# Products with the high weights first within a weight slot, in a split-precision decoder trunk

## The chip, the cores and the metric

The kernel runs on one core of one Trainium2 chip. The metric is the device time of one execution in microseconds, of which the median over several runs is given. Engines are named as in the profile: PE is TensorE, DVE is VectorE, ACT is ScalarE, POOL is GpSimd and SP is SyncE, which issues most loads.

## The reference, cut to what matters

256 positions of width 2048, one layer: a norm, one wide projection into the inputs of three branches (spatial gating, short gated convolution, sparse attention), three output projections that are gated and summed, a last product, a residual and a final norm.

```
h = rmsnorm(x, norm_g)
proj = einsum('bsd,de->bse', h, w_in)            # 2048 x 18512 weights
y_a = spatial_gating(a_u, a_v, a_ws, a_b) * silu(a_z)
y_b = short_gated_conv(b_bg, b_cg, b_x, b_conv) * silu(b_z)
y_c = dsa_attention(c_q, c_k, c_v, i_q, i_k, i_w, rel_bias, topk) * silu(c_z)
m = sigmoid(g_a) * (y_a @ p_a) + sigmoid(g_b) * (y_b @ p_b) + sigmoid(g_c) * (y_c @ p_c)
x = x + m @ w_o
out = rmsnorm(x, final_g)
```

## The kernel before

**Split operands.** Every large product is made from a high and a low part of each operand, in the 32-bit format that TensorE takes in one pass (fp32r): activations `hh` and `hl` (or `yh` and `yl`), weights `wh` and `wl`. A product h w is made of three: high by high, high activation by low weight, low activation by high weight. The fourth, low by low, is left out.

**Slots.** Weights stream through a ring of four slots. A slot holds 256 rows of the weights (ks = 2 blocks of 128) by 512 columns, 512 KB. SP loads it into `raw`. ACT rounds it into `wh` (L509, semaphore `high_split`) once TensorE has used the slot before (`sub_used`). DVE subtracts, `raw - wh`, into `wl` (L754, semaphore `low_split`), and SP may then load `raw` anew.

**Products and chunks.** `product` makes the 12 matmuls of one slot: two token tiles t of 128 positions, two blocks j, three products each, with 512 columns a matmul. The activations are stationary and the weights moving. Eight slots (g = 0 to 7) make one chunk, the projection of all 2048 rows onto 512 columns. The chunks of the projection accumulate in two PSUM banks, `acc[0]` for tile 0 and `acc[1]` for tile 1. There are 36 such chunks (phases 1 to 7), mostly in hardware loops. The output projections (four groups of three branches, four slots each) and the last product (four chunks) use other banks in turn.

**Emptying the banks.** The closing product of a chunk (`last`) signals `tile0_done` after its six matmuls of tile 0, and `sub_used` after those of tile 1. ACT then moves `acc[0]` out (`move`, L519) and counts `evac[0]`; DVE moves `acc[1]` out (`move`, L763) and counts `evac[1]`. The first product of the next chunk (g = 0, with `free=evac`) waits for `free[0]` ahead of its matmuls of tile 0, and for `free[1]` ahead of those of tile 1. Each engine's instructions run in the order in which they are written; waits are on semaphores, written out by hand.

**Around them.** The other work of DVE, ACT and POOL (top-k, softmax, the convolution, transposes) is placed by hand between their splits, and small matmuls (L1246, L1279, L1290, L1319) stand behind g = 1 of some chunks. The last two chunks' ends have forms of their own: in the last chunk the product `close` ends tile 1 early, and four products do tile 0 alone (`tiles=(0,)`). The first product of all is `first_product`, which the change doesn't touch.

Of the kernel before, what the change touches and what calls it, by code (L numbers as in the profile page):

```python
# [22 lines left out]
P = 128  # L23
SEQ = 256
D = 2048
T = SEQ // P
# [64 lines left out]
def trunk(nc, x, norm_g, w_in, a_ws, a_b, b_conv, p_a, p_b, p_c, w_o, rel_bias, final_g,  # L91
# [12 lines left out]
    with ExitStack() as ctx:  # L104
# [3 lines left out]
        def sem(name):  # L108
            return ctx.enter_context(nc.semaphore(name))
# [131 lines left out]
        high_split = sem("high_split")  # L241
        low_split = sem("low_split")
# [887 lines left out]
        def _(pe):  # L1130
            def product(n, slot, g, last, high, low, k0, q, ks=KS, free=None, dst=acc, tiles=range(T), close=False):

                pe.wait_ge(low_split, n + 1)
                w_h, w_l = (w[:, slot].rearrange("p (k c) -> p k c", k=ks) for w in (wh, wl))
                for t in tiles:
                    tok = slice(t * P, (t + 1) * P)
                    if g == 0 and free is not None:
                        pe.wait_ge(free[t], q)
                    for j in range(ks):  # L1140
                        h, l = high[:, k0 + j, tok], low[:, k0 + j, tok]
                        start, stop = g == 0 and j == 0, (last or close and t == 1) and j == ks - 1
                        pe.matmul(dst[t], h, w_h[:, j], start=start, stop=False)  # L1143
                        pe.matmul(dst[t], h, w_l[:, j], start=False, stop=False)  # L1144
                        mm = pe.matmul(dst[t], l, w_h[:, j], start=False, stop=stop)  # L1145
                    if last and t == 0:
                        mm.then_inc(tile0_done, 1)
                if T - 1 in tiles:
                    mm.then_inc(sub_used, 1)

            def transpose(dst, src, order=ident):
                return pe.transpose(dst, src, order[:])  # L1152
# [42 lines left out]
            for g in range(1, SUB):  # L1195
                for j in {1: (2, 3), 2: (4,), 3: (5,), 4: (6,), 5: (7,)}.get(g, ()):
                    transpose_x(j)
                pe.wait_ge(hl_ready, KS * g + KS)
                product(g, g % RING, g, g == SUB - 1, hh, hl, KS * g, 0)

            for k in range(KD):
                n, i = k // KW, k % KW
# [3 lines left out]
                w_h, w_l = (w[:, n, i * IKW:(i + 1) * IKW] for w in (wh, wl))  # L1206
                pe.matmul(ikw_acc, w_h, hh[:, k], start=k == 0, stop=False)  # L1207
                pe.matmul(ikw_acc, w_l, hh[:, k], start=False, stop=False)  # L1208
                mm = pe.matmul(ikw_acc, w_h, hl[:, k], start=False, stop=k == KD - 1)  # L1209
# [9 lines left out]
            for i in range(2):  # L1219
                for j in range(4):  # L1220
                    mm = transpose(bank[2 + i][:, j * P:(j + 1) * P], ws_s[:, (4 * i + j) * P:(4 * i + j + 1) * P])
# [3 lines left out]
            for t in range(T):  # L1225
                mm = pe.transpose(bank[5][:, t * IDX_HEADS:(t + 1) * IDX_HEADS], iw_s[:, t * P:(t + 1) * P],
                                  ident[IDX_DIM:IKW, IDX_DIM:IKW])
            mm.then_inc(iwt_done, 1)

            with pe.Fori(1, 4) as c:  # L1230
                for g in range(SUB):
                    product(SUB1 + SUB * c + g, (SUB1 + g) % RING, g, g == SUB - 1, hh, hl, KS * g, CH1 + c, free=evac)
# [17 lines left out]
            def index_chunk(c, before, after, first=False):  # L1250
                for g in range(SUB):
                    product(SUB2 + SUB * c + g, (SUB1 + g) % RING, g, g == SUB - 1, hh, hl, KS * g, CH2 + c, free=evac)
                    if g == 1 and before:
                        index(c - 1, first)
                    if g == 5 and after:
                        index(c)
# [69 lines left out]
            for c in range(2):  # L1326
                for g in range(SUB):
                    n = SUB * c + g
# [19 lines left out]
            for n in range(2 * SUB):  # L1348
                j, g = paired(n)
# [11 lines left out]
            for i in range(2):  # L1361
                cols, dst = slice(i * SEQ, (i + 1) * SEQ), psum[:, i, 0:SEQ]
                for k in range(RING * KS, KD):
                    slot, j = (SUB1 + k // KS) % RING, k % KS
                    w_h, w_l = (w[:, slot].rearrange("p (k c) -> p k c", k=KS)[:, j, cols] for w in (wh, wl))
                    pe.matmul(dst, hh[:, k, P:], w_h, start=k == RING * KS, stop=False)
                    pe.matmul(dst, hh[:, k, P:], w_l, start=False, stop=False)
                    mm = pe.matmul(dst, hl[:, k, P:], w_h, start=False, stop=k == KD - 1)
# [6 lines left out]
def paired(n):  # L1375

    early = SUB - 2
    return (n // early, n % early) if n < 2 * early else ((n - 2 * early) // 2, early + n % 2)
# [39 lines left out]
```

## Time and profile before

| | us |
|---|---|
| median of 3 runs | 1056.47 (1056.31 to 1056.48) |
| the profiled execution | 1056.67, of which the span is 1054.9 |
| PE busy in the span | 1044.3 (99%) |
| DVE busy | 630.5 (60%) |
| ACT busy | 486.0 (46%) |
| POOL busy | 181.5 (17%) |
| low parts of the weights, L754 | 455.1, 370 of 1.23 |
| high parts of the weights, L509 | 388.9, 370 of 1.05 |

### The profile page before, as it was taken

The page shows a single profiled execution, that of the slowest core. Times are in us where ns is not written, and L with a number is a line of the kernel's source.
Part 4 walks back from the last instruction along what each step waited for, and adds up shares of the span by engine and source line. Part 5 has one row for each costly group of instructions (what it writes and reads, how often), then busy time and mean ns, then how long its engine had stood idle before and what let it go on. Part 6 is the DMA issues. An engine that isn't in the chain of part 4 may idle for free.

```text
span 1054.9 us, 13771 instructions
## 1 busy us (share of the span) xinstructions
PE 1044.3 (99%) x4712; PEld 861.6 (82%) x4712; DVE 630.5 (60%) x783; ACT 486.0 (46%) x561; POOL 181.5 (17%) x271
## 2 busy tenths in 40 slices
PE   9999999999999999999999999999999999999997
PEld 7888888888788888888888888888888888888886
DVE  5644555555576544755666675566666566666455
ACT  7444444444453444444444453343436545544443
POOL 1100121111101400132223231233221001111003
PEclk9999999999999999999999999999999999999999
DMA  9676666666666666677777777788877557778653
GB/s 293 206 212 197 200 200 197 190 192 199 197 181 194 190 193 198 209 227 231 216 216 221 221 210 221 210 234 246 268 216 231 192 196 234 226 262 269 212 193 139
DMA packets 114583, 225.21 MB, mean 213 GB/s; under 512 B 11812, under 2 KB 12368, under 8 KB 114160
## 3 DMA queue, kind: packets, MB, share of 16 engines
q1 hardware_dynamic: 104528, 200.43, 62.5%
q0 software_dynamic: 9840, 23.75, 7.8%
q8 instruction: 21, 0.34, 0.1%
q10 hardware_dynamic: 176, 0.53, 0.1%
q14 instruction: 18, 0.15, 0.0%
HBM read 211.56 MB, written 13.12 MB: 213 GB/s over the span
## 4 chain that ended last, share of the span: by engine, by line
PE 97%; DVE 1%; ACT 1%; DMA 0%; issue 0%; SPq 0%; DVEq 0%; ACTq 0%
PE psum L1143 31%; PE psum L1145 31%; PE psum L1144 31%; PE psum L1152 0%; DMA keep<-x 0%; PE psum L1290 0%; PE psum L1247 0%; DVE wl L754 0%; PE psum L1319 0%; PE psum L1246 0%; PE psum L1181 0%; PE psum L1207 0%; PE psum L1209 0%; PE psum L1208 0%; PE psum L1280 0%
## 5 line engine op out<-in xcount | busy, mean ns | idle before, releaser
L754 DVE TENSOR_TENSOR wl<-raw,wh 128x1024 fp32r<-128x1024 f32 x370 | 455.1, 1231 | 394.3 <-ACT wh L509 393.6
L509 ACT CAST wh<-raw 128x1024 fp32r<-128x1024 f32 x370 | 388.9, 1051 | 535.4 <-PE psum L1145 528.9
L1143 PE MATMUL psum<-wh,hh 128*128 128x512 f32 x1268 | 498.6, 393 | 0.2 <-DVE keep L763 0.2
L1145 PE MATMUL psum<-wh,hl 128*128 128x512 f32 x1268 | 493.8, 389 | 0.0
L1144 PE MATMUL psum<-wl,hh 128*128 128x512 f32 x1268 | 493.6, 389 | 0.0
L1143 PEld LDWEIGHTS psum<-wh,hh 128*128 128x128 f32 x1268 | 238.0, 188 | 53.4 <-issue 2.7
L1145 PEld LDWEIGHTS psum<-wh,hl 128*128 128x128 f32 x1268 | 238.0, 188 | 50.2
L1144 PEld LDWEIGHTS psum<-wl,hh 128*128 128x128 f32 x1268 | 238.1, 188 | 48.9
L1143 PE MATMUL psum<-wh,yh 128*128 128x512 f32 x192 | 74.7, 389 | 0.0
L1144 PE MATMUL psum<-wl,yh 128*128 128x512 f32 x192 | 74.7, 389 | 0.0
L1145 PE MATMUL psum<-wh,yl 128*128 128x512 f32 x192 | 74.7, 389 | 0.0
L381 POOL DMA_DIRECT2D iq_away<-keep x32 | 18.6, 588 | 184.6 <-DVE keep L836 184.3
L1145 PEld LDWEIGHTS psum<-wh,yl 128*128 128x128 f32 x192 | 36.0, 188 | 7.5
L1144 PEld LDWEIGHTS psum<-wl,yh 128*128 128x128 f32 x192 | 36.0, 188 | 7.5
L1143 PEld LDWEIGHTS psum<-wh,yh 128*128 128x128 f32 x192 | 36.0, 188 | 7.4
L381 POOL DMA_DIRECT2D qk_away<-keep x32 | 20.7, 653 | 113.2 <-DVE keep L896 107.4
L381 POOL DMA_DIRECT2D merged_away<-ws_t x16 | 12.6, 792 | 138.9 <-DVE ws_t L1008 138.9
L381 POOL DMA_DIRECT2D cg_away<-early x32 | 20.7, 654 | 88.1 <-DVE early L952 88.1
L381 POOL DMA_DIRECT2D prob_away<-keep x32 | 19.7, 624 | 59.7 <-DVE keep L908 50.2
L763 DVE TENSOR_SCALAR keep<-psum,stats 128x512 f32<-128x512 f32 (+1 forms) x24 | 18.0, 749 | 6.2 <-PE psum L1145 6.2
L502 POOL TENSOR_TENSOR keep<-keep 128x512 f32<-128x512 f32 x7 | 10.1, 1481 | 57.8 <-DMA keep<-final_g 57.8
L519 ACT ACTIVATE keep<-psum,stats 128x512 f32 (+1 forms) x24 | 16.6, 691 | 7.5 <-PE psum L1145 7.5
(176 smaller groups left out, 470.9 us busy)
## 6 DMA issues: line engine op xcount, KB each, us to landing
raw<-w_in SPq DMA_DIRECT2D x288, 512.0 KB, 3.8
raw<-w_o SPq DMA_DIRECT2D x32, 512.0 KB, 3.9
raw<-p_c SPq DMA_DIRECT2D x16, 512.0 KB, 3.8
raw<-p_a SPq DMA_DIRECT2D x16, 512.0 KB, 4.1
raw<-p_b SPq DMA_DIRECT2D x16, 512.0 KB, 4.5
qk_away<-keep POOLq DMA_DIRECT2D x32, 64.0 KB, 3.2
keep<-qk_away POOLq DMA_DIRECT2D x8, 256.0 KB, 3.5
cg_away<-early POOLq DMA_DIRECT2D x32, 64.0 KB, 3.5
```

Source lines behind the costliest of these rows:

```text
L381: pool.dma_start(bass.AP(away.tensor, i * TURN, [[P, TURN], [TURN * P, count * QUARTERS], [1, TURN]]), src[i * TURN:(i + 1) * TURN].rearra ...
L502: pool.tensor_tensor(y_out[:, t, c], x_o[:, t, c], fg_all[:, c], ALU.mult).then_inc(xf_ready, 1)
L509: act.copy(wh[:, slot, 0:width], raw[:, slot, 0:width]).then_inc(high_split, 1)
L519: act.activation(dst, acc[0], ACT.Copy, scale=inv[:, 0:1]).then_inc(evac[0], 1)
L754: dve.tensor_tensor(wl[:, slot, 0:width], raw[:, slot, 0:width], wh[:, slot, 0:width].bitcast(F32), ALU.subtract).then_inc(low_split, 1)
L763: dve.tensor_scalar(dst, acc[1], inv[:, 1:2], None, ALU.mult).then_inc(evac[1], 1)
L1143: pe.matmul(dst[t], h, w_h[:, j], start=start, stop=False)
L1144: pe.matmul(dst[t], h, w_l[:, j], start=False, stop=False)
L1145: mm = pe.matmul(dst[t], l, w_h[:, j], start=False, stop=stop)
```

## The change

In `product`, for a product that is neither the closing one of its chunk nor the special ones of the last chunk, and that does both token tiles (`two_step`), the wait at the start is for `high_split` and not for `low_split`. The eight matmuls that use the high weights come first, h by w_h and l by w_h for each block, tile 0 and then tile 1. Behind them stands a wait for `low_split`, and then the four matmuls with the low weights. `sub_used` is counted by the last of these. All other products keep their order. Nothing else is changed.

```
-                pe.wait_ge(low_split, n + 1)
+                two_step = not (last or close) and tiles == range(T)
+                pe.wait_ge(high_split if two_step else low_split, n + 1)
...
                         pe.matmul(dst[t], h, w_h[:, j], start=start, stop=False)
-                        pe.matmul(dst[t], h, w_l[:, j], start=False, stop=False)
+                        if not two_step:
+                            pe.matmul(dst[t], h, w_l[:, j], start=False, stop=False)
                         mm = pe.matmul(dst[t], l, w_h[:, j], start=False, stop=stop)
                     if last and t == 0:
                         mm.then_inc(tile0_done, 1)
+                if two_step:
+                    pe.wait_ge(low_split, n + 1)
+                    for t in tiles:
+                        for j in range(ks):
+                            mm = pe.matmul(dst[t], high[:, k0 + j, t * P:(t + 1) * P], w_l[:, j], start=False, stop=False)
                 if T - 1 in tiles:
                     mm.then_inc(sub_used, 1)
```

On PE, the first product of a chunk of phase 1 (g = 0), before. `evac0` and `evac1` are the semaphores `evac[0]` and `evac[1]`:

```order
L1143 MATMUL psum<-wh,hh 128x512 [waits evac0,low_split]
L1144 MATMUL psum<-wl,hh 128x512
L1145 MATMUL psum<-wh,hl 128x512
L1143 MATMUL psum<-wh,hh 128x512
L1144 MATMUL psum<-wl,hh 128x512
L1145 MATMUL psum<-wh,hl 128x512
L1143 MATMUL psum<-wh,hh 128x512 [waits evac1]
L1144 MATMUL psum<-wl,hh 128x512
L1145 MATMUL psum<-wh,hl 128x512
L1143 MATMUL psum<-wh,hh 128x512
L1144 MATMUL psum<-wl,hh 128x512
L1145 MATMUL psum<-wh,hl 128x512
```

Six matmuls stand between the wait for `evac0` and the one for `evac1`. The same product after the change, where h by w_h is L1144, l by w_h is L1147 and h by w_l is L1154:

```order
L1144 MATMUL psum<-wh,hh 128x512 [waits evac0,high_split]
L1147 MATMUL psum<-wh,hl 128x512
L1144 MATMUL psum<-wh,hh 128x512
L1147 MATMUL psum<-wh,hl 128x512
L1144 MATMUL psum<-wh,hh 128x512 [waits evac1]
L1147 MATMUL psum<-wh,hl 128x512
L1144 MATMUL psum<-wh,hh 128x512
L1147 MATMUL psum<-wh,hl 128x512
L1154 MATMUL psum<-wl,hh 128x512 [waits low_split]
L1154 MATMUL psum<-wl,hh 128x512 x3
```

Four matmuls now stand between these two waits, and the wait for the low part stands ahead of the ninth matmul.

## Rows read from the trace of the kernel before

**Rows 1.** The page: busy time, the granted clock in 40 slices, the chain by engine
```profile
PE 1044.3 (99%) x4712; PEld 861.6 (82%) x4712; DVE 630.5 (60%) x783; ACT 486.0 (46%) x561; POOL 181.5 (17%) x271
...
PEclk9999999999999999999999999999999999999999
...
PE 97%; DVE 1%; ACT 1%; DMA 0%; issue 0%; SPq 0%; DVEq 0%; ACTq 0%
```

**Rows 2.** Groups by line: busy us, mean ns | idle before, releasers
```profile
L1143 PE MATMUL psum<-wh,hh 128*128 128x512 f32 x1268 | 498.6, 393 | 0.2 <-DVE keep L763 0.2
...
L1144 PEld LDWEIGHTS psum<-wl,hh 128*128 128x128 f32 x1268 | 238.1, 188 | 48.9
L1143 PEld LDWEIGHTS psum<-wh,hh 128*128 128x128 f32 x1268 | 238.0, 188 | 53.4 <-issue 2.7 <-DVE keep L763 1.9
```

**Rows 3.** Timeline (start us, us, instruction [idle before]) at a usual chunk border
```profile
511.36 0.39 PE L1143 MATMUL psum<-wh,hh 128*128 128x512 f32 x1
...
511.56 0.75 DVE L763 TENSOR_SCALAR keep<-psum,stats 128x512 f32<-128x512 f32 x1 [0.33 <-PE psum L1145]
...
512.27 0.39 PE L1144 MATMUL psum<-wl,hh 128*128 128x512 f32 x1
512.49 0.39 PE L1145 MATMUL psum<-wh,hl 128*128 128x512 f32 x1
512.65 1.23 DVE L754 TENSOR_TENSOR wl<-raw,wh 128x1024 fp32r<-128x1024 f32 x1 [0.34 <-ACT wh L509]
512.72 0.39 PE L1143 MATMUL psum<-wh,hh 128*128 128x512 f32 x1
```

**Rows 4.** Timeline of PE: the product that uses the low part above
```profile
520.89 0.39 PE L1143 MATMUL psum<-wh,hh 128*128 128x512 f32 x1
```

**Rows 5.** Timeline: a chunk border at which PE waited for the move
```profile
651.57 0.74 DVE L763 TENSOR_SCALAR keep<-psum,stats 128x512 f32<-128x512 f32 x1
...
652.37 0.19 PEld L1143 LDWEIGHTS psum<-wh,hh 128*128 128x128 f32 x1 [0.37 <-DVE keep L763]
652.37 0.50 PE L1143 MATMUL psum<-wh,hh 128*128 128x512 f32 x1
...
652.71 0.40 PE L1144 MATMUL psum<-wl,hh 128*128 128x512 f32 x1
...
654.54 0.39 PE L1143 MATMUL psum<-wh,hh 128*128 128x512 f32 x1
```

**Rows 6.** Timeline: three other chunk borders
```profile
64.02 0.39 PE L1143 MATMUL psum<-wh,hh 128*128 128x512 f32 x1
...
64.35 0.75 DVE L763 TENSOR_SCALAR keep<-psum,stats 128x512 f32 x1 [0.46 <-PE psum L1145]
...
312.97 0.74 DVE L763 TENSOR_SCALAR keep<-psum,stats 128x512 f32<-128x512 f32 x1
...
313.76 0.50 PE L1143 MATMUL psum<-wh,hh 128*128 128x512 f32 x1
314.10 0.40 PE L1144 MATMUL psum<-wl,hh 128*128 128x512 f32 x1
...
807.27 0.39 PE L1143 MATMUL psum<-wh,hh 128*128 128x512 f32 x1
...
807.58 0.74 DVE L763 TENSOR_SCALAR keep<-psum,stats 128x512 f32<-128x512 f32 x1
```

**Rows 7.** Line L763: durations min/median/max ns, what ended its idle, who waited
```profile
L763 DVE TENSOR_SCALAR keep<-psum,stats x24: 741/750/751, 33.9 to 829.2; 128x512 f32<-128x512 f32 x21, 128x512 f32 x3
L763 DVE TENSOR_SCALAR early<-psum,stats x12: 749/750/752, 129.8 to 421.9; 128x512 f32<-128x512 f32 x8, 128x512 f32 x4
L763 DVEq FUSED_REGOPS  x7: 69/80/86, 64.2 to 421.8; - x7
...
  PE psum L1145: 10.7, 30
...
  PEld psum L1143: 1.9, 5
```

## The prediction

> **What bounds the kernel now.** I read the page first. TensorE is busy for 1044.3 of 1054.9 us, its granted clock is at the full level (2.4 GHz) in all 40 slices, and 97% of the chain that ended last is TensorE's own work [rows 1]. So nothing that only moves work on another engine can save much, and everything that stops TensorE for a moment is paid in full. The groups of instructions come second: the matmuls of L1143, the first of each product, have 0.2 us of idle time ahead of them in the whole run [rows 2]. A busy share can hide small holes, since the ends of matmuls are modelled, so third I read the timeline by starts. Inside a product and across the border of two products the starts are 0.2267 us apart (0.68 us for three; 511.36 to 512.72 is six matmuls, 1.36 us) [rows 3]. A product's first matmul carries the wait for the low part, and the border costs nothing.
>
> **What the change removes.** At 311 products (251 of phase 1 to 7, 36 of the outputs, 24 of the last product) the wait at the start becomes one for the high part. To be worth something, the low part must at times be late there. It is not. TensorE frees a slot at 511.36 by ending a product; DVE starts the low part of the slot's new contents at 512.65 and takes 1.23 us [rows 3]; the product that uses them is the fourth after the one that freed the slot, and starts at 520.89 [rows 4]. The lead is 520.89 - 513.88 = 7.0 us. The start-up has less lead, but there too a product's matmuls follow the transposes ahead of it. Gain: 0.
>
> **What it adds in instructions.** No matmul is added or taken away: four products of a slot, h by w_l, move behind the eight with w_h. There is one more wait, ahead of the first of these four, with 7 us of lead. The satisfied wait at a product's border costs under 0.01 us [rows 3], so 311 more cost between 0 and 3 us; I take 0, as the row reads. The switch between the two PSUM banks inside a product happens three times in place of once; the one that rows 3 hold (512.49 to 512.72 would be its spacing, 0.2267 us) is free as well. Queued behind the new wait are only the next products, and its cover is DVE's lead of 7 us.
>
> **What it moves, and that is the cost.** In the first product of a chunk (g = 0) there is a second wait, free[1], ahead of the matmuls of token tile 1: DVE must have moved the chunk before out of the accumulator's second bank (L763). Tile 0 of that product used to hold six matmuls ahead of this wait; now it holds four, since the two with w_l went to the end. The wait is met 2 x 0.2267 = 0.453 us earlier, while the move's start is still set by the end of the chunk before. The closing product of a chunk (last) keeps its old order, so neither move starts earlier.
>
> Is there 0.453 us of slack? Call P the start of the first product. At P = 511.36 the move runs from 511.56 for 0.75 us and ends at P + 0.95; TensorE needs the bank at P + 1.36 before and will need it at P + 0.907 (the row at 512.27 is that fifth matmul) [rows 3]. From the end of a move to the matmul it releases is 0.05 to 0.06 us (651.57 + 0.74 = 652.31, matmul at 652.37) [rows 5]. So the bank comes free at P + 1.00: 0.36 us of slack turn into 0.095 us of stall.
>
> A stall also has a price of its own. After the wait at 652.37 the next matmul starts 0.34 us later, not 0.227, and nine matmuls after 652.37 the start is 654.54, or 2.17 us where 9 x 0.2267 is 2.04: the restart costs 0.13 us [rows 5]. The same is seen at 313.76, where the move ended 0.05 us ahead and the matmul itself was on time, with 0.34 us to the next [rows 6]. The weight load is the reason: at 652.37 it starts together with its matmul, after 0.37 us of idle time released by the move, where otherwise it runs ahead of it [rows 5].
>
> The Trainium skill ("TensorE: Matmul & The Clock Gate", Part 2) says that TensorE's queue pulls weight loads ahead of matmuls in flight. If that reached past an unmet wait, a stall would cost no restart, and the sum would be the 6.1 us of the second case below. The rows say that here it does not, and I go by them.
>
> Now the 36 moves [rows 7]. The first is followed by another kind of matmul, so 35 count. For 30 of the 36 DVE sat idle until TensorE's matmul, so the move came as early as it can:
> - Seven of them have a register operation between wait and move [rows 7]; at 64.02 such a move starts at P + 0.33 and ends at P + 1.08 [rows 6]. Stall 1.13 - 0.907 = 0.22, with the restart 0.36 us; x 7 = 2.5 us.
> - The other 22 (30 less the first and the seven) end at P + 0.95: 0.095 + 0.13 = 0.23 us; x 22 = 5.0 us.
>
> For six DVE was late:
> - Five end so late (651.57 and 312.97 are two) that TensorE already pays a restart there [rows 5, 6]; they lose just the 0.453 us; x 5 = 2.3 us.
> - One, at 807.58 against P = 807.27 [rows 6], ends at P + 1.05: 0.20 + 0.13 = 0.33 us.
>
> Sum: 2.5 + 5.0 + 2.3 + 0.3 = **10.1 us**. In the outputs and the last product the accumulators rotate over other banks, emptied a branch or more before; nothing is added there. Nothing hides a stall, as TensorE is the bound. The five late moves could gain from a TensorE that is slower, but DVE is back in step with TensorE in every chunk (it idles until a cast, which waits for TensorE), so I take nothing back. The profiled execution took 1056.67 us, 0.2 us above the median of 1056.47; added to the median, the sum gives **1066.6 us**, 0.96% slower.
>
> **The rivals.**
> *Stalls without a restart.* If the weight load were ready behind the wait, the cost would be 22 x 0.095 + 7 x 0.22 + 5 x 0.453 + 0.15 = 6.1 us: 1062.6 us. Against it stands the load at 652.37; for it, that all restarts seen follow long stalls but the one at 313.76. Chance 6%.
> *The low part was late after all (the other side).* Place: the start of each product. Its most is the idle time of the weight loads of L1143 above that of L1144, 53.4 - 48.9 = 4.5 us [rows 2]: 1052.0 us. It decides once the low part ends less than 0 us ahead of its product, and the lead read is 7 us. Chance 2%.
> *No stall, the change does nothing.* If TensorE's second wait were met for another reason, as when the bank counts as free before the move's row ends, slack would stay: 1056.5 us. The stall at 652.37, 0.06 us behind the row's end, speaks against it. Chance 4%.
> *The new wait costs a restart each time,* met or not: 311 x 0.13 = 40 us, 1097 us. The wait at a product's border is of the same kind and free [rows 3]. Chance 3%.
>
> **How the numbers follow.** 85% for the forecast. Its own bounds are the 6.1 us of the case without restarts and 10.1 + 3 us, if each new wait costs the 0.01 us that the rows can't exclude; with the offset that is 1062.6 to 1069.6, and the range is 1062.0 to 1069.5. The other cases outside it hold 9% and are left out. A measurement of this kernel tells 0.2% (2.1 us) from no change. Slower by more: 85 + 6 + 3 = 94%, within: 4%, faster: 2%.
>
> **What would show it.** In the profile after, the first matmul of tile 1 in the first product of each chunk (L1144 there, waiting for evac1) has 35 gaps of some 0.32 us or more ahead of it and 0.34 us behind it, released by DVE's move; the weight load of that line shows waits for L763 of 35 in place of 5. All other spacing stays 0.2267 us, and the new line of w_l products has no idle time ahead. The prediction is wrong if these gaps are missing, if the w_l line shows idle time, or if the spacing elsewhere moves.

## The result and the profile after

| | before | after |
|---|---|---|
| median, us (runs) | 1056.47 (4) | 1066.16 (4; 1065.82 to 1066.43) |
| ratio, 95% interval | | 1.009 (1.0075 to 1.0105) |
| profiled execution, us | 1056.67 | 1066.43 |
| its span, us | 1054.9 | 1064.7 |

The kernel became slower by 0.9%, 9.7 us. The forecast was 1066.6 us. The page after, at the place of [rows 1]:

```profile
PE 1051.9 (99%) x4712; PEld 859.1 (81%) x4712; DVE 629.9 (59%) x783; ACT 485.6 (46%) x561; POOL 182.3 (17%) x271
...
PEclk9999999999999999999999999999999999999999
...
PE 94%; DVE 3%; ACT 1%; issue 0%; DMA 0%; DVEq 0%; SPq 0%; ACTq 0%
```

The count of matmuls and the granted clock are the same. In the chain DVE has 3% where it had 1%: TensorE is now held up by DVE more often. The share of busy time alone would hide it, as it reads 99% both times. The groups of instructions tell more, against [rows 2] (L1144 is what L1143 was, L1154 the low-weight products that moved):

```profile
L1144 PE MATMUL psum<-wh,hh 128*128 128x512 f32 x1268 | 502.0, 396 | 2.6 <-DVE keep L763 2.1
L1147 PE MATMUL psum<-wh,hl 128*128 128x512 f32 x1268 | 494.2, 390 | 0.0
L1154 PE MATMUL psum<-wl,hh 128*128 128x512 f32 x1100 | 294.4, 389 | 0.0
...
L1144 PEld LDWEIGHTS psum<-wh,hh 128*128 128x128 f32 x1268 | 238.0, 188 | 66.1 <-DVE keep L763 10.6 <-DVE early L763 4.9 <-issue 2.7
```

The line with the new wait, L1154, has no idle time. The weight loads of L1144 have 66.1 us of idle time ahead where those of L1143 had 53.4, and 15.5 us of it now end with DVE's move. The line of the move itself, against [rows 7]:

```profile
L763 DVEq FUSED_REGOPS  x7: 69/80/86, 63.8 to 426.1; - x7
...
  PE psum L1147: 10.8, 30
...
  PEld psum L1144: 15.8, 35
  PE psum L1144: 2.1, 5
```

DVE is idle until TensorE's matmul ahead of 30 moves, as before, so these moves come as early as they did. But 35 weight loads wait for a move in place of 5: one at each border. A usual border in the timeline, against [rows 3] (columns: start, us, instruction, idle before):

```profile
516.83 0.39 PE L1144 MATMUL psum<-wh,hh 128*128 128x512 f32 x1
...
517.03 0.75 DVE L763 TENSOR_SCALAR keep<-psum,stats 128x512 f32<-128x512 f32 x1 [0.33 <-PE psum L1147]
...
517.50 0.39 PE L1147 MATMUL psum<-wh,hl 128*128 128x512 f32 x1
517.83 0.19 PEld L1144 LDWEIGHTS psum<-wh,hh 128*128 128x128 f32 x1 [0.36 <-DVE keep L763]
517.83 0.50 PE L1144 MATMUL psum<-wh,hh 128*128 128x512 f32 x1
...
518.17 0.40 PE L1147 MATMUL psum<-wh,hl 128*128 128x512 f32 x1
...
518.41 0.40 PE L1144 MATMUL psum<-wh,hh 128*128 128x512 f32 x1
...
518.65 0.40 PE L1147 MATMUL psum<-wh,hl 128*128 128x512 f32 x1
```

P, the start of the chunk's first product, is 516.83 here. The move ends at 517.78, P + 0.95 as before, and the fifth matmul starts 0.05 us later. Two distances of starts are 0.33 and 0.34 us where 0.227 is usual: 0.10 us of stall and 0.11 us of restart. The next two are still 0.24 us. The whole border costs 0.27 us (the distance from this move to the next is 23.40 us, and was 23.13); the forecast had 0.23. At one of the late moves, which had 0.63 us between two starts before (628.59 to 629.22), the gap has grown by the two matmuls that are missing:

```profile
634.81 0.39 PE L1147 MATMUL psum<-wh,hl 128*128 128x512 f32 x1
635.10 0.74 DVE L763 TENSOR_SCALAR keep<-psum,stats 128x512 f32<-128x512 f32 x1
...
635.90 0.50 PE L1144 MATMUL psum<-wh,hh 128*128 128x512 f32 x1 [0.70 <-DVE keep L763]
```

The gap is 1.09 us, against 0.63 + 0.45.

**A measure without the start-up.** The spans also hold a start-up, the time up to about the first move, that varies from execution to execution (last section). The distance from the second move to the last leaves it out. Before:

```profile
64.35 0.75 DVE L763 TENSOR_SCALAR keep<-psum,stats 128x512 f32 x1 [0.46 <-PE psum L1145]
...
829.23 0.75 DVE L763 TENSOR_SCALAR keep<-psum,stats 128x512 f32<-128x512 f32 x1 [0.41 <-PE psum L1145]
```

And after:

```profile
63.94 0.75 DVE L763 TENSOR_SCALAR keep<-psum,stats 128x512 f32 x1 [0.46 <-PE psum L1147]
...
838.79 0.75 DVE L763 TENSOR_SCALAR keep<-psum,stats 128x512 f32<-128x512 f32 x1 [0.41 <-PE psum L1147]
```

That is 764.88 us before and 774.85 us after, 9.97 us more over 34 borders. The 35th lies behind the last move. From the last move to the end of the span it is 225.67 and 225.91 us. Together that is 10.2 us, and 0.4 us of it is given back in this one execution, whose second move starts at 63.94 and not at 64.35.

### The profile page after: what moved, and what is told of

The parts are those of the page before. It is cut to its first block, busy times and chain, and to the rows that moved or that the text cites. A ratio compares the mean times of both kernels' runs of the same rounds, so it can differ in the third digit from the quotient of the medians.

```text
span 1064.7 us, 13771 instructions
## 1 busy us (share of the span) xinstructions
PE 1051.9 (99%) x4712; PEld 859.1 (81%) x4712; DVE 629.9 (59%) x783; ACT 485.6 (46%) x561; POOL 182.3 (17%) x271
## 4 chain that ended last, share of the span: by engine, by line
PE 94%; DVE 3%; ACT 1%; issue 0%; DMA 0%; DVEq 0%; SPq 0%; ACTq 0%
PE psum L1144 31%; PE psum L1147 30%; PE psum L1154 26%; PE psum L1146 4%; DVE wl L754 1%; ACT wh L509 0%; DVE keep L763 0%; PE psum L1159 0%; DMA keep<-x 0%; PE psum L1297 0%; PE psum L1254 0%; PE psum L1326 0%; PE psum L1253 0%; DVE early L763 0%; DVE early L969 0%
## 5 line engine op out<-in xcount | busy, mean ns | idle before, releaser
L1144 PE MATMUL psum<-wh,hh 128*128 128x512 f32 x1268 | 502.0, 396 | 2.6 <-DVE keep L763 2.1
L1147 PE MATMUL psum<-wh,hl 128*128 128x512 f32 x1268 | 494.2, 390 | 0.0
L1154 PE MATMUL psum<-wl,hh 128*128 128x512 f32 x1100 | 294.4, 389 | 0.0
L1144 PEld LDWEIGHTS psum<-wh,hh 128*128 128x128 f32 x1268 | 238.0, 188 | 66.1 <-DVE keep L763 10.6
L1147 PEld LDWEIGHTS psum<-wh,hl 128*128 128x128 f32 x1268 | 238.1, 188 | 48.2
L1154 PEld LDWEIGHTS psum<-wl,hh 128*128 128x128 f32 x1100 | 206.5, 188 | 43.7
L1144 PE MATMUL psum<-wh,yh 128*128 128x512 f32 x192 | 74.8, 390 | 0.0
L1147 PE MATMUL psum<-wh,yl 128*128 128x512 f32 x192 | 74.7, 389 | 0.0
L1146 PE MATMUL psum<-wl,hh 128*128 128x512 f32 x168 | 65.4, 389 | 0.0
L1144 PEld LDWEIGHTS psum<-wh,yh 128*128 128x128 f32 x192 | 36.1, 188 | 7.8 <-DVE keep L763 0.4
L1147 PEld LDWEIGHTS psum<-wh,yl 128*128 128x128 f32 x192 | 36.0, 188 | 7.5
L1154 PE MATMUL psum<-wl,yh 128*128 128x512 f32 x144 | 38.5, 389 | 0.0
L1154 PEld LDWEIGHTS psum<-wl,yh 128*128 128x128 f32 x144 | 27.0, 188 | 5.6
L763 DVE TENSOR_SCALAR keep<-psum,stats 128x512 f32<-128x512 f32 (+1 forms) x24 | 18.0, 749 | 6.1 <-PE psum L1147 6.1
```

Of the source, the lines that this page charges most:

```text
L763: dve.tensor_scalar(dst, acc[1], inv[:, 1:2], None, ALU.mult).then_inc(evac[1], 1)
L1154: mm = pe.matmul(dst[t], high[:, k0 + j, t * P:(t + 1) * P], w_l[:, j], start=False, stop=False)
```

## The experiments

All differences in this table are between the second and the last move of one profiled execution, read like the rows above, against 764.88 us before. "Ahead" is the number of matmuls of the first product (or products) that stand ahead of the wait for the second bank. The ratios are taken against executions of the kernel before from beside each experiment, with a median of 1056.11 us for e1, e2, e3 and e5 and of 1056.3 us for e4, e6 and e9. Each distance is from one execution, but distances of kernels that are alike at the borders agree: within 0.07 us for the kernel before, e1 and e4, and within 0.11 us for the change, e2 and e3.

| kernel | ahead | distance, us | more than before | loads that wait for L763 | median, us | ratio, 95% interval |
|---|---|---|---|---|---|---|
| before | 6 | 764.88 | | 5 | 1056.47 | |
| the change | 4 | 774.85 | 9.97 | 35 | 1066.16 | 1.009 (1.0075 to 1.0105) |
| e1_first_old | 6 | 764.81 | -0.07 | 5 | 1056.53 | 1.000 (0.9991 to 1.001) |
| e2_first_only | 4 | 774.77 | 9.89 | 35 | 1066.12 | 1.010 (1.0083 to 1.0117) |
| e3_low_at_start | 4 | 774.88 | 10.00 | 35 | 1067.12 | 1.0103 (1.0087 to 1.012) |
| e4_six_ahead | 6 | 764.87 | -0.01 | 5 | 1056.62 | 1.0003 (0.9994 to 1.0013) |
| e5_two_ahead | 2 | 790.35 | 25.47 | 35 | 1081.96 | 1.0244 (1.0227 to 1.0261) |
| e6_five_ahead | 5 | 767.55 | 2.67 | 12 | 1058.91 | 1.0028 (1.0018 to 1.0037) |
| e9_two_slots_tile0 | 12 | 763.42 | -1.46 | 0 | 1055.1 | 0.9991 (0.9982 to 1.0) |

### Where the loss is: all products but the first, and the first alone

```
# e1_first_old
-                two_step = not (last or close) and tiles == range(T)
+                two_step = not (last or close) and tiles == range(T) and g != 0
# e2_first_only
-                two_step = not (last or close) and tiles == range(T)
+                two_step = not (last or close) and tiles == range(T) and g == 0
```

> The change everywhere but in the first product of a chunk (g = 0), which keeps the old order with six matmuls ahead of the wait for the second bank. Theory (all of the loss is the 35 earlier waits at g = 0): 1056.5 us, within 0.5 of the kernel before; the weight load of L1144 waits for L763 at 5 places. Rival (the loss comes from the order itself, the added wait in the slot or the bank switches, spread over all 311 products): 47 of the 311 products are of g = 0, so some 85% of the loss stays, 1064.7 us.

> The change in the first product of each chunk alone; all others keep the old order. Theory: the full loss, 1066.2 us (+9.7). Rival (spread over all products): 15% of it, 1058 us.

With the old order in the first product alone, nothing is left of the loss. With the new order there alone, all of it is there. The line L763 of e1_first_old reads as before:

```profile
  PE psum L1147: 10.6, 30
...
  PEld psum L1144: 1.9, 5
  PE psum L1144: 0.2, 1
```

In e1_first_old 260 products keep the new order (the trace has 1040 matmuls of the line L1154, four a product), so 51 of the 311 are of g = 0, not 47 as the expectation says. By the right count 84% of the loss would stay in the rival's case, and the rival falls all the same. Between the second and the last move lie 204 of the 260. With their high part first, their added wait and their three bank switches they neither gain nor lose: -0.07 us in all. From the last move to the end, where 44 more lie, it is 225.65 us (225.67 before). That also answers what the change was to bring: where the low part is 7 us early, waiting for the high part alone gains nothing.

The other 12 lie ahead of the second move, and the low part may be less early there. In the change it is 21.28 us from the first matmul of the second product to the first move (12.22 to 33.50), and 30.44 us from there to the second move. Before it was 21.30 us (12.62 to 33.92) and 30.43 us. So nothing is gained there either.

### The waits on the low part

```
# e3_low_at_start, against the change
-                pe.wait_ge(high_split if two_step else low_split, n + 1)
+                pe.wait_ge(low_split, n + 1)
...
                 if two_step:
-                    pe.wait_ge(low_split, n + 1)
```

> The order of the change, but the wait for the low part stands at the start of the product, as before, and there is none in the middle. Theory (the waits on the low part are always met early and cost nothing): 1066.2 us, as the change. Rival (a second wait in each of 311 products costs something): faster than the change by 311 times its price, so 1063 us at 0.01 us each. If waiting for the high part alone at the start gained something, this one is slower than the change.

The distance differs from the change by 0.03 us in 774.85. By itself this shows only that the 238 added waits in it cost as much as the earlier wait on the high part gains. That both are nothing follows with the lead of 7.0 us [rows 3, 4], by which nothing can be gained, and with the line L1154, which has no idle time ahead. The median is 1.0 us higher than the change's, and all four executions are slower than all four of the change, so this needs an answer. Of the profiled execution's extra, 0.68 us lies ahead of the second move (64.62 against 63.94), and 0.62 us of that in `first_product` (7.90 to 12.07, against 7.88 to 11.43), whose code is the same in both. From there to the first move it is 21.32 us, against 21.28. The intervals of the two ratios overlap. Whether `first_product` is also what made the other three executions slower isn't shown.

### The dose

```
# e5_two_ahead, against the change
                         pe.matmul(dst[t], h, w_h[:, j], start=start, stop=False)
...
+                        if two_step and g == 0 and free is not None and t == 0:
+                            continue
                         mm = pe.matmul(dst[t], l, w_h[:, j], start=False, stop=stop)
...
+                if two_step and g == 0 and free is not None:
+                    for j in range(ks):
+                        pe.matmul(dst[0], low[:, k0 + j, 0:P], w_h[:, j], start=False, stop=False)
```

> A larger dose: in the first product of a chunk only two matmuls (h by w_h of tile 0) stand ahead of the wait for the second bank, in place of four; those of l by w_h of tile 0 come after tile 1's. Theory: each of 34 borders that already stall (35 less the one at 108 us, which had 0.1 us of slack) loses two more matmuls' time, 0.453 us, so 15.4 us more, and the one at 108 us about 0.5: 1066.2 + 15.9 = 1082.1 us. Rival (a stall's price is mainly the fixed restart, whatever the distance): 1066 to 1067 us.

Two matmuls fewer ahead cost 15.5 us more than the change by the distances (25.47 - 9.97), and 34 x 0.453 is 15.4. The median is 1081.96 us where 1082.1 were expected. The rival, by which a stall costs the restart whatever its length, falls. A usual border of this kernel, P at 526.45:

```profile
526.65 0.75 DVE L763 TENSOR_SCALAR keep<-psum,stats 128x512 f32<-128x512 f32 x1 [0.33 <-PE psum L1149]
527.45 0.19 PEld L1144 LDWEIGHTS psum<-wh,hh 128*128 128x128 f32 x1 [0.81 <-DVE keep L763]
527.46 0.50 PE L1144 MATMUL psum<-wh,hh 128*128 128x512 f32 x1 [0.39 <-DVE keep L763]
...
527.79 0.39 PE L1149 MATMUL psum<-wh,hl 128*128 128x512 f32 x1
```

The bank comes free at P + 1.00 again. The third matmul starts at 527.46 where it was due at 526.90, 0.55 us late, and the next start is still 0.33 us away: the stall grows with the distance, the restart doesn't.

### Five and six ahead

```
# e4_six_ahead (i = 2) and e6_five_ahead (i = 1), against the change, behind the four matmuls of tile 0; the last loop over w_l begins behind them
+                    if two_step and g == 0 and free is not None and t == 0:
+                        pe.wait_ge(low_split, n + 1)
+                        for j in range(i):
+                            pe.matmul(dst[0], high[:, k0 + j, 0:P], w_l[:, j], start=False, stop=False)
```

> The change with a repair: in the first product of a chunk the two low-weight products of tile 0 (and the wait for the low part) go back in front of the wait for the second bank, so six matmuls stand ahead of it again; all else is the order of the change. Theory: the loss is gone, 1056.5 us, 5 borders at which the weight load of L1144 waits for L763. Rival (mixing the orders, waits or bank switches cost something): some of the 9.7 us stays.

> Between the two: five matmuls ahead of the wait for the second bank. The bank comes free at P + 1.00 at 22 borders and is needed at P + 1.133. Theory (a stall's price is the distance plus a weight load that can't run ahead, 0.11 us, and none once the bank is free over 0.11 us early): 22 borders cost nothing; the six with the register operation, free at P + 1.13, pay the restart alone, 0.13 each; the five late ones 0.227 each; the one at 807 us about 0.1: 0.8 + 1.1 + 0.1 = 2.0 us, so 1058.2 us. Rival (the restart is paid whenever the wait isn't met well before): 22 x 0.13 = 2.9 us more, 1061.1 us. By a straight line between four and six ahead: 1061.3 us.

Six ahead repairs the change within 0.01 us of distance, though the order inside tile 0 is still the new one. So it isn't the order inside the product that counts but how many matmuls stand ahead of the wait.

Five ahead costs 2.67 us where 2.0 were expected, and far from the 5.0 of a straight line between six and four ahead (half of 9.97). Three borders of this kernel. A usual one (P at 513.31, the move from 513.51 to 514.26, bank needed at 514.45):

```profile
514.22 0.39 PE L1151 MATMUL psum<-wl,hh 128*128 128x512 f32 x1
514.32 0.19 PEld L1144 LDWEIGHTS psum<-wh,hh 128*128 128x128 f32 x1
514.45 0.40 PE L1144 MATMUL psum<-wh,hh 128*128 128x512 f32 x1
514.68 0.40 PE L1147 MATMUL psum<-wh,hl 128*128 128x512 f32 x1
```

One with the register operation (bank free at the moment at which it is needed):

```profile
423.71 0.75 DVE L763 TENSOR_SCALAR early<-psum,stats 128x512 f32 x1 [0.47 <-PE psum L1147]
...
424.28 0.39 PE L1151 MATMUL psum<-wl,hh 128*128 128x512 f32 x1
424.51 0.19 PEld L1144 LDWEIGHTS psum<-wh,hh 128*128 128x128 f32 x1 [0.27 <-DVE early L763]
424.51 0.50 PE L1144 MATMUL psum<-wh,hh 128*128 128x512 f32 x1
...
424.85 0.39 PE L1147 MATMUL psum<-wh,hl 128*128 128x512 f32 x1
```

And the one that was at 807 us before:

```profile
811.19 0.19 PEld L1144 LDWEIGHTS psum<-wh,hh 128*128 128x128 f32 x1 [0.24 <-DVE keep L763]
811.22 0.47 PE L1144 MATMUL psum<-wh,hh 128*128 128x512 f32 x1
...
811.53 0.39 PE L1147 MATMUL psum<-wh,hl 128*128 128x512 f32 x1
```

At the first the weight load starts 0.13 us ahead of its matmul, and neither that matmul nor the next is late. At the second the matmul is on time, the load starts together with it, and the next start is 0.34 us away. At the third the load is 0.03 us ahead, and the next start is 0.31 us away. In the second and the third the next matmul starts 0.34 us after the weight load that waited, as it does at 517.83, at 527.45 and at 652.37 [rows 5], wherever the load's own matmul stands. So the restart is counted from the load. At the usual 0.227 us between matmuls it would vanish, as an estimate, once that load starts some 0.11 us ahead (0.34 - 0.227); the rows have 0.03 us, where it is paid in part, and 0.13 us, where it isn't.

Border by border, the late moves cost 0.22 to 0.28 us, those with the register operation 0.11 to 0.16 us (nothing at 108 us), the one at 807 us 0.11 us and the usual ones between 0 and 0.06 us, 0.02 us on average. That average was not in the expectation. Over the usual borders it makes 0.5 us of the 0.7 us by which the distance exceeds the 2.0.

### A version that is ahead of both

```
# e9_two_slots_tile0, against the kernel before, at the head of product()
+                if free is evac and dst is acc and tiles == range(T) and g < 2:
+                    mine = (n, slot, g, last, high, low, k0, q, ks, free, dst)
+                    product(*mine, tiles=(0,))
+                    if g == 0:
+                        held.append(mine)
+                    else:
+                        product(*held.pop(), tiles=(1,))
+                        product(*mine, tiles=(1,))
+                    return
```

> A version meant to beat both: the order of the kernel before, but at the start of a chunk the matmuls of tile 0 of the first two slots come first (12 matmuls) and then those of tile 1 of both, so the wait for the second bank has 12 matmuls ahead. Theory: the stalls that the kernel before still has at five borders go too, 0.40 + 0.10 + 0.12 us and five restarts of 0.13 us, 1.3 us in all: 1055.2 us, no wait for L763 left. Against it: the first slot is freed 1.36 us later; with 7 us of lead that costs nothing. If the lead were smaller than read, casts would come late and it would be slower than before.

No weight load waits for the move any more; the list of who waited is empty:

```profile
  PE psum L1156: 10.0, 28
who waited for it (us, times):
```

The distance is 1.46 us shorter than before, where the five stalls and restarts were put at 1.3 us. The median is 1055.1 us, and 1055.2 were expected, but the interval of the ratio, 0.9982 to 1.0, reaches no change: the trace shows the gain, the timing only agrees with it. As no load waits for a move any more, nothing is left to win by more matmuls ahead of this wait.

## Why the prediction was right

- **Gain 0, added wait 0.** Right. e3_low_at_start and e1_first_old show that the wait for the high part and the added wait together move the distance between the second and the last move by less than 0.1 us. With 7.0 us of lead for the low part [rows 3, 4] nothing was there to gain, so the waits cost nothing.
- **The second bank is needed 0.453 us earlier.** Right, and the whole of the loss: e2_first_only has it all, e4_six_ahead none.
- **0.095 us of stall and 0.13 us of restart at the usual borders.** The two gaps of the border at 516.83 give 0.10 + 0.11 us. Over eight borders of this kind from row to row (moves at 443.55 to 628.42 before) the move falls behind its place before by 2.02 us, 0.25 us each, a little above the 0.23 of the sum. A part of it is that up to four distances behind the restart are 0.233 to 0.24 us, so the sign "all other spacing stays 0.2267 us" did not hold strictly.
- **0.36 us at the seven with a register operation.** Six lost 0.33 to 0.37 us. The seventh, at 108 us, lost 0.07: two small matmuls stand between the closing product and the first one there, so the move starts at P + 0.18 (107.86 against 107.68) and not at P + 0.33, and the first distance of starts is 0.31 us (107.68 to 107.99). The bank is then free just in time, with a part of the restart left to pay. The forecast had counted this border like the others, 0.3 us too much; so 34 borders have a stall, not 35.
- **0.453 us at the five late ones.** They lost 0.42 to 0.50 us. That DVE would not be earlier there was right too.
- **The sum, 10.1 us.** Measured 10.2 us without the start-up: 0.4 us more at the usual borders, 0.3 us less at 108 us. The mechanism and the size of each kind of border are right; that the sum comes within 0.1 us is partly luck, as these two misses nearly cancel.
- **The rivals.** A restart is paid wherever the wait is met late, also after stalls of 0.1 us, so the case without restarts falls. The 35 loads that wait for the move rule out the case without a stall. A restart at each new wait would be 40 us, and 10.2 us were lost in all. A low part that was late would have made e1_first_old faster than before, and it is not. The Trainium skill ("TensorE: Matmul & The Clock Gate", Part 2) says that weight loads are pulled ahead of matmuls in flight. The traces agree between matmuls, where the load starts 0.227 us ahead of its own. Behind an unmet wait it is not so: at 517.83 the load starts with its matmul. That the load is the cause of the restart's price is inferred from these rows and from e6_five_ahead; no run changed the load itself.

## What to carry to other kernels

Where an engine is the bound and shares a buffer with another in turns, count its instructions between the end of one use and the next need, for each buffer. Moving work "behind" inside a unit takes it out from in front of some later wait, and that wait can matter more than the one relieved. A wait that is met well ahead costs nothing. Here one met 0.13 us ahead was free and one met 0.03 us ahead was not: what counts is when TensorE's weight load behind the wait can start, not only its matmul.

## What the runs showed that was not expected

The code up to the end of `first_product` is the same in all nine kernels, yet the first move starts between 33.0 and 34.2 us after the span's start (33.9 before, 33.5 after, 33.0 in e2_first_only, 34.2 in e3_low_at_start and e6_five_ahead). In the trace after, TensorE's first transposes of x start 0.1 us earlier, at 5.68 and not at 5.78, as both times they wait for the load of x, and `first_product` takes 3.55 us, not 3.84 (7.88 to 11.43 and 7.99 to 11.83). Why `first_product` varies isn't shown. So differences below some 1 us between single executions of this kernel can be start-up, and the distance between two rows behind it tells 0.1 us where the whole run doesn't.
